# A streaming encoder step: low-rank pairs between the projections, and five of the six conditioning turns streamed later

## The chip, the core and the metric

The kernel runs on one core of one Trainium2 chip, in one launch. The metric is the device time of that core in microseconds (us), measured several times and given as the median of the runs.

## The reference, cut to what matters

One step of an encoder of two layers, for 256 prompt tokens and 32 sample tokens, 288 columns together, with a model width of 1024. Everything is float32. Layer 0 mixes tokens with an RWKV-7 recurrence, layer 1 with forgetting attention. Each layer ends with a mixture of 16 experts in 4 groups. A conditioning vector per sequence gives shift, scale and gate for every sub-layer:

```python
sh1, sc1, gt1, sh2, sc2, gt2 = split(silu(c) @ ada_w[l] + ada_b[l], 6)
h = x * (1 + sc1) + sh1
# layer 0: xx = previous row of h - h ; mix(i) = h + xx * mu[i]
r, k, v = mix(0) @ w_rkv[0], mix(1) @ w_rkv[1], mix(2) @ w_rkv[2]
w = low rank pair of mix(3) (tanh between) ; a = low rank pair of mix(4) ; g = low rank pair of mix(5)
# recurrence over tokens on r, decay(w), k, v, normed k, a ; group norm ; * g ; @ w_o
# layer 1: K, V = x @ kv_w ; Q = h @ b_wq ; attention ; @ b_wo
x = layer_norm(ALPHA * x + gt1 * y)
h = x * (1 + sc2) + sh2 ; y = experts(h) ; x = layer_norm(ALPHA * x + gt2 * y)
```

`ada_w` is 2 x 1024 x 6144. Shift and scale of a sub-layer are wanted before it, its gate after it.

## The kernel before, in words

Activations lie in one SBUF array, `arena`, with the 1024 features as 8 groups of 128 partitions by 288 columns. Weights come in pieces of 2 MB: `ring` holds two (a **half** is 512 output columns of a projection). `project(mi, ...)` is a projection of 8 tiles. A tile is 128 output rows from 8 products of 128 x 128 by 288, and the hardware runs each float32 product as two records, so a tile is 16 records. Four PSUM banks take the tiles in turn, and ScalarE's `empty` copies them out. `tile_done` counts tiles over the whole kernel, `tile_free` the emptied ones. Projections 0, 1, 2 are r, k, v; 3 is `w_o`; 4, 5, 6 are K, Q, V of layer 1; 7 is `b_wo`.

The conditioning is 24 **slots** of 2 MB weights, four to a **turn**. A slot is 16 records on TensorE (L556, `ada_slot`), counted in `ada_done`. When the four of a turn are done, ScalarE copies a row block (`rows_of`, L1583), TensorE turns it (`ada_columns`, four transposes), and VectorE adds the bias (`parts`) and, where a scale is made, adds one (`one_more`). Turns 0 to 2 are layer 0, turns 3 to 5 layer 1; a turn gives two of the six parts of its layer in order, so turn 3 gives shift and scale of the attention, and turn 5 the last scale and gate of layer 1.

Before the change, turn 0 runs at the start. Turns 1 to 3 are threaded between the tiles of projections 0, 1 and 2. Turn 4 runs after the first layer norm, and turn 5 (L895 to L901) after the experts of layer 0. VectorE makes `h`, the six mixed inputs and all else that leads to the recurrence; the three low-rank pairs (L583, L594), the key norms (L602) and their broadcast (L610) follow the third projection.

The recurrence (`wkv`) is five chunks. Each of its products is a job in an order written out by hand, one list for each engine: `WKV_PE` (PE is TensorE), `WKV_DVE` (VectorE), `WKV_ACT` (ScalarE), `WKV_POOL` (GpSimd). A job of TensorE is 32 records (L641, L654); W, G and Y have one to three such terms (L648); KR is 32 records of double width (L685). The five chunks need 65 jobs on L641, 15 on L654, 33 terms on L648 and 5 of KR. PSUM banks are taken round robin.

All weight pieces are issued by SP on one queue, in program order, each behind its own wait. A wait of SP holds every issue that stands behind it. For a half the wait is the last tile of the half that it overwrites:

```python
def half(mi, j):
    ...
        sp.wait_ge(s["tile_done"], (mi - 1) * 8 + 4 * (j + 1))
    weights(mi * 2 + (ADA_SLOTS + j), j)
```

The experts come through four slots of 3 MB; a pair of further jobs follows for experts with more than 64 tokens; each layer has one such pair here. Their outputs go through memory (`zbuf`) and are read back on ScalarE's queue (L1748).

## Time and profile before

| | us |
|---|---|
| median of 3 runs | 1244.69 (1244.32 to 1246.96) |
| profiled execution, its own time | 1240.52 |
| its span, first to last instruction | 1238.9 |
| TensorE busy | 990.1 (80%) |
| VectorE, ScalarE, GpSimd busy | 322.6, 222.4, 134.0 |

TensorE has its matmuls in rows marked PE and its weight loads in rows marked PEld. Times are microseconds from the start of the span. A granted clock of 1.0 is TensorE's full clock, 2.4 GHz, and 0.5 is 1.2 GHz. Of the chain that ended last, TensorE holds 62% and transfers 25%.

### The profile page before, as it was taken

The page shows a single profiled execution, that of the slowest core. Times are in us where ns is not written, and L with a number is a line of the kernel's source. Part 1 is how long each engine was busy: PE and PEld are TensorE (multiplying, and loading weights), DVE is VectorE, ACT ScalarE, POOL GpSimd, SP SyncE. Part 2 cuts the span into 40 slices and gives each one's busy share as a digit, 9 for nine tenths or more (in the row PEclk, how much of TensorE's full clock was granted, in tenths as well). Part 3 has the DMA queues.
Part 4 walks back from the last instruction along what each step waited for, and adds up shares of the span by engine and source line. Part 5 has one row for each costly group of instructions (what it writes and reads, how often), then busy time and mean ns, then how long its engine had stood idle before and what let it go on. Part 6 is the DMA issues. An engine that isn't in the chain of part 4 may idle for free.

```text
span 1238.9 us, 18631 instructions
## 1 busy us (share of the span) xinstructions
PE 990.1 (80%) x7938; PEld 652.4 (53%) x7938; DVE 322.6 (26%) x842; ACT 222.4 (18%) x503; POOL 134.0 (11%) x152
## 2 busy tenths in 40 slices
PE   2499998999968928887766999999999971987845
PEld 0154775899845524444334775546456750543423
DVE  0501114655444331111134000211112143111115
ACT  0000115333312411110014111112111040211002
POOL 0000000220100025221111000000000003421110
PEclk9699998899988968998977998555555885999976
DMA  9999320000032585999952335210000017699931
GB/s 391 406 376 369 134 81 1 3 4 4 12 145 90 230 334 188 430 424 428 389 210 101 136 135 211 107 45 35 10 0 0 1 63 287 243 425 426 429 134 44
DMA packets 24826, 231.66 MB, mean 187 GB/s; under 512 B 6832, under 2 KB 7312, under 8 KB 14224
## 3 DMA queue, kind: packets, MB, share of 16 engines
q1 hardware_dynamic: 12096, 203.91, 40.3%
q0 software_dynamic: 9024, 17.20, 4.1%
q10 hardware_dynamic: 3632, 9.47, 2.1%
q8 instruction: 58, 0.95, 0.3%
q14 instruction: 16, 0.13, 0.0%
HBM read 224.56 MB, written 16.32 MB: 194 GB/s over the span
## 4 chain that ended last, share of the span: by engine, by line
PE 62%; DMA 25%; DVE 5%; ACT 3%; issue 3%; POOL 1%; ACTq 0%; SPq 0%; DVEq 0%; POOLq 0%
PE ps L527 19%; DMA arena<-in_experts 14%; PE ps L826 5%; PE ps L641 5%; DMA ring<-in_w 4%; PE ps L556 2%; PE ps L969 2%; PE ps L966 2%; PE ps L507 2%; PE ps L648 2%; DMA arena<-in_w 2%; PE ps L837 2%; PE ps L967 2%; PE ps L773 2%; DMA arena<-zbuf 1%
## 5 line engine op out<-in xcount | busy, mean ns | idle before, releaser
L527 PE MATMUL ps<-arena,ring 128*128 128x288 f32 (+1 forms) x1024 | 258.2, 414 | 5.7 <-DVE arena L1263 4.9
L527 PEld LDWEIGHTS ps<-arena,ring 128*128 128x128 f32 x1024 | 195.4, 193 | 73.8 <-issue 16.6
L826 PE MATMUL ps<-arena 128*64 128x256 f32 x1152 | 151.5, 422 | 41.9 <-DMA arena<-in_experts 41.7
L826 PEld LDWEIGHTS ps<-arena 128*64 128x64 f32 x1152 | 88.8, 152 | 96.8 <-DMA arena<-in_experts 38.4
L507 PE MATMUL ps<-con,arena 128*128 128x128 f32 (+3 forms) x254 | 60.2, 360 | 38.9 <-DVEq L1468 21.4
L507 PEld LDWEIGHTS ps<-con,arena 128*128 128x128 f32 (+3 forms) x254 | 36.5, 171 | 85.0 <-issue 35.1
L556 PE MATMUL ps<-arena,csil 128*32 128x512 f32 x304 | 42.1, 686 | 39.0 <-DMA arena<-in_w 22.8
L1412 DVE TENSOR_TENSOR arena<-arena,ps 128x128 f32<-128x128 f32 x36 | 10.4, 288 | 234.8 <-ACT arena L1713 234.8
L837 PE MATMUL ps<-arena 128*64 128x512 f32 x288 | 67.8, 593 | 1.6 <-DVE arena L1415 1.6
L641 PE MATMUL ps<-arena 64*64 64x64 f32 x1888 | 60.9, 218 | 4.0 <-DVE arena L1192 1.6
L507 PE MATMUL ps<-con,ring 128*128 128x128 f32 x144 | 23.4, 291 | 47.2 <-DMA ring<-hbuf,TBL 47.2
L641 PEld LDWEIGHTS ps<-arena 64*64 64x64 f32 x1888 | 58.6, 135 | 4.6 <-DVE arena L1192 1.7
L1595 ACT ACTIVATE arena<-ps 128x288 f32<-128x288 f32 (+1 forms) x48 | 19.7, 410 | 207.7 <-PE ps L527 207.7
L1898 POOL DMA_INDIRECT zbuf<-arena,TBL x32 | 32.1, 1004 | 173.3 <-DVE arena L1419 167.6
L507 PEld LDWEIGHTS ps<-con,ring 128*128 128x128 f32 x144 | 17.8, 150 | 50.1 <-issue 48.9
L1710 ACT ACTIVATE arena<-ps 128x512 f32<-128x512 f32 x36 | 21.3, 597 | 124.3 <-PE ps L507 121.7
L556 PEld LDWEIGHTS ps<-arena,csil 128*32 128x32 f32 x304 | 9.6, 119 | 61.4 <-issue 52.9
L1713 ACT ACTIVATE arena<-ps 128x128 f32<-128x128 f32 x36 | 10.0, 277 | 174.9 <-PE ps L826 174.9
L1875 POOL DMA_INDIRECT tbl<-ENT,SLOT x12 | 11.7, 975 | 269.9 <-DVEq L1377 266.9
L1277 DVE SCALAR_TENSOR_TENSOR arena<-ps,mod,arena 128x256 f32<-128x256 f32 x64 | 20.6, 363 | 64.6 <-PE ps L527 60.5
L1531 DVE TENSOR_REDUCE arena<-ps 128x1 f32<-128x128 f32 (+1 forms) x32 | 10.0, 353 | 104.9 <-PE ps L969 104.9
L1653 ACT ACTIVATE arena<-ps 128x512 f32<-128x512 f32 x44 | 26.0, 595 | 53.0 <-PE ps L641 45.9
(270 smaller groups left out, 1208.1 us busy)
## 6 DMA issues: line engine op xcount, KB each, us to landing
arena<-in_experts SPq DMA_DIRECT2D x36, 3072.0 KB, 18.1
ring<-in_w SPq DMA_DIRECT2D x21, 2048.0 KB, 7.9
arena<-in_w SPq DMA_DIRECT2D x19, 2048.0 KB, 12.3
arena<-zbuf ACTq DMA_DIRECT2D x8, 512.0 KB, 7.2
arena<-in_lora SPq DMA_DIRECT2D x1, 2560.0 KB, 32.0
hbuf<-arena ACTq DMA_DIRECT2D x4, 512.0 KB
arena<-in_ck POOLq DMA_DIRECT2D x4, 512.0 KB, 4.6
arena<-in_cv POOLq DMA_DIRECT2D x4, 512.0 KB, 5.0
```

The lines of the kernel that those rows point to most:

```text
L507: return nc.tensor.transpose(out, in_, ident[0:n, 0:n])
L527: last = mm(ps[:, tile % 4, 0:T], wslot[j][:, k, o * P:(o + 1) * P], rhs_at(k), start=k == 0, stop=k == KT - 1)
L556: last = mm(ps[32 * q:32 * q + 32, 4 + turn % 2, :], c2[:, 2 * j + k, :], w[:, k, q, :], start=j == 0 and k == 0, stop=j == ADA_TURN - 1 a ...
L641: last = mm(o, lhs[r, k, :], rhs[r, k, :], start=True, stop=True)
L648: last = mm(ps[r, bank, k * 64:(k + 1) * 64], lhs[r, k, :], rhs[r, k, :], start=n == 0, stop=n == len(terms) - 1)
L773: last = mm(ps[:, 4, 0:T], co("mean"), acts(ZB[n])[:, k, :], start=k == 0, stop=k == KT - 1)
L826: last = mm(ps[64 * j:64 * j + 64, 2 + b, 0:256], xselT[b][:, o:o + C], ewgu[slot][:, k, j * 256:(j + 1) * 256], start=k == 0, stop=k == K ...
L837: last = mm(ps[64 * n:64 * n + 64, 4 + b, :], hidT[b][:, f * C:(f + 1) * C], ewd[slot][:, f, n * 512:(n + 1) * 512], start=f == 0, stop=f ...
L966: mm(o, sel, nF[r16, 0:w], start=True, stop=False)
L967: mm(ps[:, b, c0 + w - P:c0 + w], ident, co("cmask"), start=False, stop=False, skip_group_check=True)
L1653: ins = Ac(B[dst], src, ACT.Copy, scale=-1.0 if product == "Bt" else 1.0)
L1898: Pl.indirect_dma_start(out=zbuf[layer], out_offset=bass.IndirectOffsetOnAxis(ap=idx, axis=0), in_=y, in_offset=None, bounds_check=4 * T - ...
```

## The change

The three low-rank pairs move between the projections: pair 0 after projection 0, pair 1 after projection 1, pair 2 after projection 2. The key norms and their broadcast move into projection 2 (behind its tiles 1 and 4). The mixed inputs are made in the order r, w, k, a, v, g. `h` is made by ScalarE, group by group, the differences by VectorE, and the two edge columns by GpSimd.

Of the conditioning turns only turn 0 stays ahead of the recurrence. Turns 1 and 2 become jobs inside it (`ada01` is slot 0 of turn 1), each slot loaded into `ring`'s first piece when the slot before it is done. Turn 3 takes the place after the first layer norm. Turns 4 and 5 run in projections 4, 5 and 6, one slot behind every third tile, through one 2 MB buffer. The three projections are no longer a loop, and the copy of `x` for it goes. The job lists of the recurrence are ordered anew, with the PSUM bank of each written beside it.

The diff, cut; `lora` and `key_norms` are shown as they are after.

```diff
-EARLY_TURNS = 4
+ADA_BANK, COL_BANK = (4, 7, 7, 4, 4, 5), (6, 7, 7, 6, 6, 7)
...
+    Vt0:0 Vt1:1 Bt0:2 ada01 L0:3 L1:4 Kt0:5 RB0:6 D20:0 KR0:1 D21:5 X20:3 W0:0 D40:6 X21:1 Kt1:2
+    D41:5 X40:3 D8T0:4 X41:0 D8T1:6 X80:2 ada11 X81:1 P160:5 KR1:3 X160:0 P161:6 ada21 P320:2 X161:1
+    W1:5 X320:3 P321:4 Bt1:0 U0:6 ada31 Y0:2 cols1 G0:1 L2:5 X321:3 RB1:4 Kt2:0 U1:6 D22:2 KR2:0
+    X22:3 Y1:4 D42:6 G1:5 L3:2 X42:0 D8T2:1 Vt2:3 Bt2:4 X82:6 D23:5 W2:0 P162:1 RB2:3 X23:4 X162:2
+    D43:6 Kt3:5 Vt3:0 P322:1 X43:3 D8T3:4 X322:2 KR3:5 U2:0 X83:1 Bt3:3 Y2:4 G2:2 ada02 P163:5 L4:6
+    W3:0 X163:1 D24:3 RB3:4 P323:2 X24:5 Kt4:0 X323:6 D44:1 ada12 U3:3 X44:4 D8T4:2 Y3:5 G3:0 X84:6
+    KR4:3 ada22 P164:1 Vt4:2 Bt4:5 X164:0 W4:6 P324:3 RB4:4 X324:1 U4:2 ada32 Y4:5 cols2 G4:0
...
+    vX40 vX41 vX80 X8T0 vX81 X8T1 KQ1 RK1 vX160 X16T0 vX161 X16T1 vX320 qx3 mod1 bx2 Sa0 S0 D2 vX321
...
+    vRB3 vX24 vX323 D4T4 vX44 Sa3 S3 vX84 X8T4 KQ4 RK4 vX164 X16T4 vRB4 vX324 mod2 Sa4 S4
...
+    vP160 vP161 vP320 vW1 e23 vP321 vBt1 vU0 rows1 vY0 e12 e32 e42 vKt2 vU1 vD22 vY1 e13 vD42 e33
...
+    vW3 vD24 vP323 vKt4 vD44 vU3 vD8T4 vY3 vP164 vVt4 vBt4 vW4 vP324 vU4 rows2 vY4
...
+        def ada_buf(turn, j):
+            if turn == 0:
+                return cut((6 * ACOL, 6 * ACOL + WCOL, 3 * ACOL, 11 * ACOL)[j], WCOL)
+            if turn == 3:
+                return (cut(3 * ACOL, WCOL), cut(12 * ACOL, WCOL), ring[:, 0:WCOL], ring[:, WCOL:2 * WCOL])[j]
+            return ring[:, 0:WCOL] if turn < 3 else cut(14 * ACOL, WCOL)
...
+            def ada_weights(turn, j):
+                sp.dma_start(ada_buf(turn, j), I["w"][turn * ADA_TURN + j]).then_inc(s[f"ada_in{j}"], 16)
+            for j in range(ADA_TURN):
+                ada_weights(0, j)
             for j in range(2):
-                ada_weights(j, j)
-            for j in range(2):
-                weights(2 + j, j)
+                weights(ADA_SLOTS + j, j)
             sp.dma_start(lw, I["lora"]).then_inc(s["lora_in"], 16)
...
+            for n in range(2, 6):
                 half(n // 2, n % 2)
...
+            sp.wait_ge(s["tile_done"], 20)
+            for turn in (1, 2):
+                for j in range(ADA_TURN):
+                    if turn > 1 or j:
+                        sp.wait_ge(s["ada_done"], turn * ADA_TURN + j)
+                    ada_weights(turn, j)
+            sp.wait_ge(s["ada_done"], 3 * ADA_TURN)
             half(3, 0)
             sp.wait_ge(s["prod_ready"], 1)
             sp.wait_ge(s["st_out"], 32)
             half(3, 1)
...
-                if layer == 0:
-                    sp.wait_ge(s["ada_done"], 4 * ADA_TURN + 3)
-                    late_weights(5, 0)
...
-                if layer == 0:
-                    for j in range(1, ADA_TURN):
-                        sp.wait_ge(s["dn_mm"], NE - 1 if j == 1 else NE)
-                        late_weights(5, j)
             moe_loads(0)
-            sp.wait_ge(s["ada_done"], 5 * ADA_TURN + 1)
             half(4, 0)
...
             sp.wait_ge(s["zsum"], 2)
             sp.wait_ge(s["o_over"], 2)
             half(4, 1)
-            with sp.Fori(5, 8) as i:
-                for j in range(2):
-                    half(i, j)
+            ada_weights(4, 0)
+            piece = 4 * ADA_TURN + 1
+            for n, pieces in ((10, 2), (11, 1), (12, 1), (13, 1), (14, 1), (15, 1)):
+                half(n // 2, n % 2)
+                for _ in range(pieces):
+                    sp.wait_ge(s["ada_done"], piece)
+                    ada_weights(piece // ADA_TURN, piece % ADA_TURN)
+                    piece += 1
+            assert piece == ADA_SLOTS
...
+            def lora(n):
+                c0, c1 = ((0, 64), (64, 128), (128, 256))[n]
+                pe.wait_ge(s["lora_in"], 16)
+                pe.wait_ge(s["mix_ready"], KT + 2 * n + 1)
+                if n:
+                    pe.wait_ge(s["lora2_act"], KT * n)
+                if n == 2:
+                    pe.wait_ge(s["kk_ready"], KT)
                 for k in range(KT):
+                    last = mm(ps[0:c1 - c0, 4 + n, 0:T], lora1[:, k, c0:c1], mixed(2 * n + 1)(k),
                               start=k == 0, stop=k == KT - 1)
                 last.then_inc(s["lora1_done"], 1)
+                w, rows = LORA2[n]
                 pe.wait_ge(s["lora1_act"], n + 1)
                 for k in range(KT):
                     c = n * KT + k
+                    if k >= 3:
                         pe.wait_ge(s["lora2_act"], c - 2)
                     mm(ps[:, 4 + c % 3, 0:T], w[0:rows, k * P:(k + 1) * P], lh[0:rows, n, :],
                        start=True, stop=True).then_inc(s["lora2_done"], 1)
...
+            def key_norms(tile):
+                if tile == 1:
                     pe.wait_ge(s["kk_sq"], 1)
                     hs = co("headsel").rearrange("p (k h) -> p k h", k=KT)
                     for k in range(KT):
+                        last = mm(ps[0:16, 7, 0:T], hs[:, k, :], acts(A_Y)[:, k, :],
                                   start=k == 0, stop=k == KT - 1)
                     last.then_inc(s["norm_mm"], 1)
+                if tile == 4:
+                    pe.wait_ge(s["norm_root"], 1)
+                    pe.wait_ge(s["lora2_act"], 2 * KT)
+                    for k in range(KT):
+                        if k >= 3:
+                            pe.wait_ge(s["kk_ready"], k - 2)
+                        mm(ps[:, 4 + k % 3, 0:T], hselT[:, k, :], rn[0:16, :], start=True, stop=True)\
+                            .then_inc(s["bc_mm"], 1)
+            project(0, mixed(0), ready="mix_ready")
...
+            project(1, mixed(2))
+            lora(1)
+            pe.wait_ge(s["mix_ready"], KT + 4)
+            project(2, mixed(4), then=key_norms)
+            lora(2)
...
-            with pe.Fori(0, 3) as i:
-                project(i + 4, lambda k: arena[:, bass.ds(i * ACOL + k * T, T)], loads=(3, 2))
+            pe.wait_ge(s["h_ready"], H0 + 2 * KT)
+            def conditioning(mi):
+                def then(tile):
+                    n = (mi - 4) * 8 + tile
+                    if n % 3 == 2:
+                        piece = 4 * ADA_TURN + n // 3
+                        ada_slot(piece // ADA_TURN, piece % ADA_TURN)
+                    if n == 13:
+                        ada_columns(4)
+                return then
+            project(4, lambda k: X[:, k, :], then=conditioning(4))
+            project(5, lambda k: Hh[:, k, :], then=conditioning(5))
+            project(6, lambda k: X[:, k, :], then=conditioning(6))
+            pe.wait_ge(s["f_neg"], 1)
+            ada_columns(5)
...
+            dve.sem_inc(s["mod_go"], 1)
+            XX = acts(A_XX)
+            def mix(n):
+                i = MIXES[n]
                 for k in range(KT):
+                    if n == 0:
+                        dve.wait_ge(s["h_ready"], k + 1)
+                        for a, b in STREAMS:
+                            did(V.tensor_tensor(XX[:, k, a + 1:b], Hh[:, k, a:b - 1], Hh[:, k, a + 1:b], ALU.subtract))
+                        settle()
+                        dve.wait_ge(s["xx_edge"], k + 1)
                     last = V.scalar_tensor_tensor(cut((11 + n % 3) * ACOL + k * T, T), XX[:, k, :],
+                                                  v(f"mu{i}", k), Hh[:, k, :], ALU.mult, ALU.add)
+                    if n == 0:
+                        last.then_inc(s["mix_ready"], 1)
+                if n:
+                    last.then_inc(s["mix_ready"], 1)
+            for n in range(3):
+                mix(n)
+            dve.wait_ge(s["tile_done"], 8)
+            mix(3)
+            dve.wait_ge(s["lora1_done"], 1)
+            mix(4)
...
+            dve.sem_inc(s["decay_ready"], 1)
+            dve.wait_ge(s["tile_done"], 16)
+            mix(5)
+            dve.wait_ge(s["tile_free"], 16)
+            dve.wait_ge(s["mix_ready"], KT + 5)
...
+                if name == "mod":
+                    parts(i)
+                    if i == 2:
+                        dve.wait_ge(s["mod_ready"], 3 * ADA_TURN)
+                        one_more((0, 4))
+                    return
                 B, (t0, n) = SETS[i % 2], wkv_tokens(i)
...
-                    parts(4)
+                    parts(3)
+                    dve.wait_ge(s["mod_ready"], 4 * ADA_TURN)
+                    one_more((1, 1))
...
-            parts(5)
-            dve.wait_ge(s["mod_ready"], ADA_SLOTS)
-            one_more((1, 4))
...
+            parts(4)
+            parts(5)
+            dve.wait_ge(s["mod_ready"], ADA_SLOTS)
+            one_more((1, 4))
             dve.wait_ge(s["tile_free"], 56)
...
+            def modulate(first, layer, comp):
+                for k in range(KT):
+                    if first is not None:
+                        act.wait_ge(s["x_ready"], first + k + 1)
+                    for st, (a, b) in enumerate(STREAMS):
+                        last = Ac(Hh[:, k, a:b], X[:, k, a:b], ACT.Identity, scale=m(layer, comp + 1, k, st),
+                                  bias=m(layer, comp, k, st))
...
+            empty(0, lambda k: acts(A_R)[:, k, :])
+            lora_evac(0)
+            empty(1, lambda k: acts(A_K)[:, k, :])
+            lora_evac(1)
+            act.wait_ge(s["norm_inv"], 1)
+            Ac(rn[:], rn[:], ACT.Sqrt).then_inc(s["norm_root"], 1)
+            act.wait_ge(s["lora2_act"], 16)
+            for k in range(KT):
+                last = Ac(acts(A_Y)[:, k, :], acts(A_A)[:, k, :], ACT.Identity, scale=v("k_a", k),
+                          bias=omka[:, k:k + 1])
+            last.then_inc(s["ka_ready"], 1)
+            empty(2, lambda k: acts(A_V)[:, k, :])
...
+            act.wait_ge(s["decay_ready"], 1)
+            act.wait_ge(s["tile_done"], 24)
+            for job in WKV_ACT[0:3]:
+                wkv(job)
+            lora_evac(2)
             act.wait_ge(s["pre_ready"], 1)
...
-                    rows_of(5)
...
+            empty(4, lambda k: acts(A_KO)[:, k, :])
+            empty(5, lambda k: acts(A_Q)[:, k, :], rows_of, {3: 4})
+            empty(6, lambda k: acts(A_VO)[:, k, :], rows_of, {7: 5})
...
+            XX = acts(A_XX)
+            for k in range(KT):
+                pool.wait_ge(s["h_ready"], k + 1)
+                Pl.tensor_scalar(XX[:, k, 0:1], Hh[:, k, 0:1], -1.0, None, ALU.mult)
+                Pl.tensor_tensor(XX[:, k, TP:TP + 1], v("shift", k), Hh[:, k, TP:TP + 1], ALU.subtract)\
+                    .then_inc(s["xx_edge"], 1)
```

## Rows read from the trace of the kernel before

**Rows 1.** The page, its span in 40 slices: granted clock in tenths.
```profile
PEclk9699998899988968998977998555555885999976
```

**Rows 2.** Windows: length, TensorE busy us (records), granted clock, DMA share, GB/s.
```profile
284.00:306.00 22.00, 22.00 (x729) 1.00 0.02 4
...
332.00:348.00 16.00, 11.79 (x367) 1.00 0.02 3
```

**Rows 3.** Timeline of the start: start, us, engine, line, operation, [idle before].
```profile
31.03 3.62 PE L556 MATMUL ps<-ring,csil 128*32 128x512 f32 x16 [2.98 <-DMA ring<-in_w]
...
36.90 4.33 DVE L1086 TENSOR_SCALAR arena<-arena,mod 128x256 f32<-128x256 f32 x16
```

**Rows 4.** The chain, in order of time: start, us, what.
```profile
59.58 1.85 PE ps L556 x16
...
140.92 38.80 PE ps L527 x160
179.73 11.99 PE ps L583 x48
192.30 4.12 PE ps L594 x16
196.41 3.98 PE ps L602 x16
...
229.69 0.93 PE ps L641 x32
...
235.29 1.75 PE ps L685 x32
```

**Rows 5.** Timeline, both edges of the recurrence.
```profile
224.16 0.46 DVE L1147 TENSOR_TENSOR arena<-arena 128x288 f32<-128x288 f32 x1
...
347.45 0.43 PE L648 MATMUL ps<-ring,arena 64*64 64x64 f32 x8
...
349.73 3.52 DVE L1233 SCALAR_TENSOR_TENSOR arena<-arena,vec 128x288 f32<-128x288 f32 x8 [3.13 <-DMA out_pwkv<-arena]
```

**Rows 6.** Timeline, work of ScalarE that moves or that changes place.
```profile
206.67 4.24 ACT L1620 ACTIVATE arena<-arena,omka,vec 128x288 f32<-128x288 f32 x8
...
216.45 1.28 ACT L1634 ACT_TABLE_LOAD   x1
...
653.79 6.48 ACT L1686 ACTIVATE arena<-arena,mod 128x256 f32<-128x256 f32 x16 [1.31 <-DVE arena L1298]
```

**Rows 7.** Two 2 MB pieces issued back to back by SP, by line.
```profile
L395 SPq DMA_DIRECT2D ring<-in_w x1: 328/328/328, 353.3 to 353.3; - x1
...
DMA to landing us min/median/max: 7.9/7.9/7.9
L436 SPq DMA_DIRECT2D arena<-in_w x1: 432/432/432, 353.7 to 353.7; - x1
...
DMA to landing us min/median/max: 12.4/12.4/12.4
```

**Rows 8.** Timeline, end of layer 0's experts; last two: chain, reading back, both layers.
```profile
566.70 0.45 SPq L436 DMA_DIRECT2D ring<-in_w  x1
...
573.66 8.44 SPq L447 DMA_DIRECT2D arena<-in_experts  x2
...
584.00 5.36 PE L826 MATMUL ps<-arena 128*64 128x256 f32 x32 [2.85 <-DMA arena<-in_experts]
...
604.33 5.36 PE L826 MATMUL ps<-arena 128*64 128x256 f32 x32 [4.27 <-DMA arena<-in_experts]
...
622.45 10.89 DMA arena<-zbuf
...
1201.11 7.40 DMA arena<-zbuf
```

**Rows 9.** K, Q, V in the chain; then the timeline behind it.
```profile
668.44 93.13 PE ps L527 x384
...
762.36 0.46 DVE L1513 TENSOR_SCALAR arena<-arena 128x576 f32 x1 [85.19 <-ACT arena L1595]
```

More of the change, by code:

```diff
@@ L104 @@
 WKV_PE = """
-    Vt0 Vt1 Bt0 L0 Kt0 L1 Kt1 Bt1 D20 KR0 D21 X20 W0 D40 X21 RB0 D41 X40 D8T0 X41 D8T1 X80 KR1 P160
-    X81 W1 X160 P161 RB1 X161 P320 P321 X320 X321 U0 U1 G0 Y0 G1 L2 Y1 Kt2 D22 KR2 L3 X22 Vt2 D42
-    Bt2 D23 W2 X42 D8T2 X23 RB2 X82 D43 Kt3 Vt3 P162 X43 D8T3 X162 KR3 P322 X83 Bt3 X322 RB3 P163 U2
-    X163 G2 Y2 W3 L4 P323 Kt4 Vt4 X323 D24 KR4 X24 U3 D44 Bt4 G3 X44 D8T4 Y3 X84 W4 P164 RB4 X164
-    P324 X324 U4 G4 Y4
+    Vt0:0 Vt1:1 Bt0:2 ada01 L0:3 L1:4 Kt0:5 RB0:6 D20:0 KR0:1 D21:5 X20:3 W0:0 D40:6 X21:1 Kt1:2
@@ L129 @@
+WKV_PE = [job.split(":")[0] for job in WKV_PE]
+ASIDE = ("ada0", "ada1", "ada2", "ada3", "rows", "cols", "mod")
 class Turns:
@@ L134, in __init__ @@
         for job in jobs:
-            self.at[job] = len(self.at) + 1
-        self.all = len(jobs)
+            if job[:-1] not in ASIDE:
+                self.at[job] = len(self.at) + 1
+        self.all = len(self.at)
     def after(self, i, *names):
@@ L142, with emptied, wkv_before @@
 PE_TURN, DVE_TURN, ACT_TURN, POOL_TURN = Turns(WKV_PE), Turns(WKV_DVE), Turns(WKV_ACT), Turns(WKV_POOL)
-EMPTIED = {"L": ("wkv_dve", "E32"), "KR": ("wkv_dve", "RK"), "RB": ("wkv_dve", "vRB"), "G": ("wkv_dve", "S"),
+EMPTIED = {"L": ("wkv_dve", "E32"), "KR": ("wkv_dve", "RK"), "RB": ("wkv_dve", "vRB"),
            **{n: ("wkv_dve", "v" + n) for n in ("X2", "X4", "X8", "X16", "X32")},
            **{n: ("wkv_act", "v" + n) for n in ("Vt", "Bt", "Kt", "D2", "D4", "D8T", "P16", "P32", "W", "U", "Y")}}
-def wkv_banks():
-    bank, before, last, at = {}, {}, {}, 0
-    for job in WKV_PE:
-        wide = 2 if job[:-1] == "KR" else 1
-        if wide == 2 and at % 8 == 7:
-            at += 1
-        bank[job] = at % 8
-        before[job] = [last[b] for b in range(at % 8, at % 8 + wide) if b in last]
-        for b in range(at % 8, at % 8 + wide):
+def emptied(job):
+    name, i = job[:-1], int(job[-1])
+    if name == "G":
+        return "wkv_dve", DVE_TURN.after(i, "S" if i == 1 else "Sa")
+    signal, evac = EMPTIED[name]
+    return signal, (DVE_TURN if signal == "wkv_dve" else ACT_TURN).after(i, evac)
+def wkv_before():
+    before, last = {}, {}
+    for job, b0 in BANK.items():
+        banks = range(b0, b0 + (2 if job[:-1] == "KR" else 1))
+        before[job] = sorted({last[b] for b in banks if b in last})
+        for b in banks:
             last[b] = job
-        at += wide
-    return bank, before
-BANK, BEFORE = wkv_banks()
+    return before
+BEFORE = wkv_before()
 def build(nc, I, O):
@@ L529, in project @@
                         last.then_inc(s["tile_done"], 1)
-                        if turn and o == 1 and 1 < turn + j <= EARLY_TURNS:
-                            ada_columns(turn + j - 1)
+                        if then:
+                            then(tile)
             pe.wait_ge(s["csil_ready"], 1)
@@ L539, in ada_slot @@
             def ada_slot(turn, j):
-                slot = ADA_TURN * turn + j
-                if turn in late:
-                    buf, name, loads = late[turn][j]
-                    pe.wait_ge(s[name], 16 * loads)
-                elif turn == 0 and j >= 2:
-                    pe.wait_ge(wready[j - 2], 16)
-                    buf = ring[:, (j - 2) * WCOL:(j - 1) * WCOL]
-                else:
-                    pe.wait_ge(s[f"ada_in{j % 2}"], 16 * (slot // 2 if turn else 1))
-                    buf = aslot[j % 2]
+                pe.wait_ge(s[f"ada_in{j}"], 16 * (turn + 1))
+                if turn in (2, 4, 5) and j == 0:
+                    pe.wait_ge(s["mod_ready"], turn * ADA_TURN)
+                buf = ada_buf(turn, j)
                 w = buf.rearrange("p (k q n) -> p k q n", k=2, q=4)
@@ L618, in product @@
                 name, i = job[:-1], int(job[-1])
+                if name == "cols":
+                    ada_columns(i)
+                    return
+                if name[:3] == "ada":
+                    ada_slot(i, int(name[3]))
+                    return
                 B, bank = SETS[i % 2], BANK[job]
                 for prev in BEFORE[job]:
-                    signal, evac = EMPTIED[prev[:-1]]
-                    turn = DVE_TURN if signal == "wkv_dve" else ACT_TURN
-                    pe.wait_ge(s[signal], turn.after(int(prev[-1]), evac))
+                    signal, count = emptied(prev)
+                    pe.wait_ge(s[signal], count)
                 def dve_did(*names):
```

238 lines of the change are left out of this document (70 added, 168 removed).

## The prediction

> **What bounds the kernel now.** I read the page first, then windows, then the chain, and then the timeline wherever the change adds or takes away work. In dense stretches TensorE is busy through the whole window at the full clock, 2.4 GHz, and transfers hardly run: 22.00 of 22.00 us in the recurrence [rows 2]. Only its end has holes, 11.79 of 16.00 [rows 2]. The three projections K, Q, V stand in the chain as one piece of TensorE, 384 records in 93.13 us [rows 9]. The experts of layer 0 are bound by their weights: TensorE waits for them before each gate product [rows 8]. In attention the granted clock is half, 1.2 GHz [rows 1]; nothing of the change lies inside it. So every record of TensorE taken from a dense stretch counts in full, every record put into one costs in full, and a transfer costs nothing until TensorE stands at its wait.
>
> **Start of the kernel.** The four pieces of turn 0 are issued in the order of before, so the last slot still starts at 31.03 and VectorE could still start on `h` at 36.90 [rows 3]. ScalarE now makes `h`: 16 instructions took it 6.48 [rows 6], 0.81 a group. VectorE follows with two differences and a mix, each no longer than its 0.46 for 288 columns [rows 5]; GpSimd's two one-column operations have no row and lie beside these. Tile 0 of projection 0 takes its groups as they come. The last group is ready at 44.2 if ScalarE paces it (0.8 + 8 x 0.81 after 36.9, rounded) and at 48 if VectorE does at 1.3 a group. I take 1.05 a group, tile 0 finished at 47.0, and 1.7 more since the next records begin at half clock: 48.7.
>
> From there TensorE is dense. A tile is 3.88 (160 records, ten tiles, in 38.80) [rows 4], and 23 are left: 89.2. A low-rank pair is 4.0 for its first product (11.99 / 3), 0.6 for ScalarE between, and 4.12 for its second [rows 4]: three make 26.2. The key norms are 3.98 [rows 4]. The broadcast has VectorE between its products at about 0.97 a group, two operations of 0.46 [rows 5], of which TensorE waits for six: 5.6. Sum: 48.7 + 89.2 + 26.2 + 4.0 + 5.6 = 173.7, and 0.3 for waits: 174.0. Everything else is cover. Mixes, scans and the key's square lie under projections 1 and 2. ScalarE's root and its 4.24 [rows 6] lie under tiles 2 and 3 of projection 2; by my count they end 0.5 before tile 4 wants a free bank, so this cover is thin, and each us it is short costs one. The exponentials and two table loads of 1.28 [rows 6] lie under the first product of pair 2.
>
> Before, VectorE let the recurrence go at 224.6 [rows 5]. This part gives **-50.7**. It is twelve slots less, the loads that held them, and the chain of norm, root and broadcast no longer laid end to end.
>
> **The recurrence.** Work of TensorE: 65 + 15 + 33 jobs or terms at 0.93 and 5 at 1.75 [rows 4], 113.8. Before, it ran from 224.7 to 347.9 [rows 5], so 9.4 was idle or cold, 4.2 of it in the last 16 us [rows 2]. Added are eight slots at 1.85 [rows 4], 14.8, and two sets of transposes, 1.3: 129.9. The slots share one buffer, so each load is issued when the slot before is done and lands 7.9 later [rows 7]. Behind `ada11` stand X81, P160, KR1, X160, P161, which is 4 x 0.93 + 1.75 = 5.5: TensorE waits 2.4. Behind `ada21` stand seven jobs, 6.5: 1.4. The other gaps are over 9. In the tail the new order leaves one bare hand-over (X324 to U4, ScalarE's or VectorE's 0.6 and its signals, 0.9), as `ada22` and `ada32` fill others. With 1.5 for what I don't see, the recurrence takes 136.1 instead of 123.2: **+12.9**. Nothing at all of the idle time could be filled (+17), or all but the loads (+10).
>
> G4 is now the last job, and VectorE may not go on before the state made from it is in memory. Before, 96 records (2.8) of Y4 stood behind G4, so from G4's end to L1233 it was 4.6 and from the last product 1.9 [rows 5]. **+2.7**.
>
> Turn 3 takes the very place that turn 4 had: nothing.
>
> **Experts of layer 0.** The first piece of turn 5 stood in the queue ahead of the two further experts (566.70, then 573.66) [rows 8]. A 2 MB piece takes the queue 4.9: the second of a pair lands at 353.7 + 12.4, the first at 353.3 + 7.9 [rows 7]. The last gate product waited for its expert, 4.27 [rows 8], so it comes 4.9 earlier. Reading back took 10.89 here, beside the pieces of turn 5 and of K, and 7.40 in layer 1 without them [rows 8]: 3.5. Together **-8.4**. The slots of turn 5 themselves lay under the reading back and gave nothing.
>
> **K, Q, V: the step that decides.** One slot stands behind tiles 2, 5, 8, ..., 23. SP has one queue, and its list is: half 10, pieces 17 and 18, half 11, piece 19, half 12, 20, half 13, 21, half 14, 22, half 15, 23. Half 10 waits for tile 3, each next one for four tiles more, so half 15 waits for tile 23, the last. A piece behind a half is issued with it and lands 12.9 after the tile's end, 12.8 by the pair and 0.1 for the signal [rows 7]. What TensorE has to do until then:
> slot 17 wanted behind tile 5, two tiles, 7.8: waits 5.1. Slots 18, 19 are issued after a slot and have three tiles, 11.6, against 7.9: nothing. Slot 20 lands 12.9 after tile 11 and is wanted 14.2 after: nothing. Slot 21, two tiles: 5.1. Slot 22, one tile, 3.9: 9.0. Slot 23, no tile: 12.9.
> After a wait of 2.98 the slot at 31.03 took 3.62, against 1.85 in a dense stretch [rows 3, 4]; waits of 2.85 and 4.27 were followed by slow records too [rows 8]. So slots 16, 18, 19, 20 cost 1.85 each (7.4) and 17, 21, 22 cost 3.62 (10.9). With the waits (19.2) and one set of transposes (0.7) the stage is 38.2 longer: **+38.2**.
>
> The last slot is worse, since VectorE's `parts(5)` now stands ahead of the staging for attention. Before, staging began at 762.36, 0.8 after the last record [rows 9]. After, it is 12.9 for the load, 3.6 for the slot, 0.7 for ScalarE's rows, 0.8 for the transposes, 0.8 for the bias and the added one: 18.8, so 18.0 more, and 0.5 as attention starts at half clock: **+18.5**. Waiting with VectorE is ScalarE, for the transposes of V.
>
> The Trainium skill's page "TensorE: Matmul & The Clock Gate", section "HAM oscillation", says that a matmul stage broken by waits for transfers falls back to the slow clock and starts cold each time; the trace agrees, and without it the sum would be about 7 lower. "DMA: Bandwidth & Descriptors", section "Where 436 GB/s comes from", has memory bind a core at about 358 GB/s; by that estimate a 2 MB piece would take 5.9 and each of the four pairs would cost 1.0 more, +4. The trace differs, 4.9, and decides.
>
> **Sum.** -50.7 + 12.9 + 2.7 - 8.4 + 38.2 + 18.5 = +13.2. The profiled execution's own time is 1240.5, and so 1253.7; the median of the runs shown is 4.2 higher, 1244.7, and so **1258**.
>
> **Rivals.** *Nearly the forecast, but the late loads cost less*: the clock stays up over the 5 us waits, and the waits of the recurrence are covered, -8.8: 1249, with the start 2 better 1247. Near no change. Against it stand the slow records after 2.98 [rows 3].
> *Faster*: the second piece of each pair lands with the first. Then slots 17 and 21 find their data and stay fast (2 x 6.7), slot 22 and the hand-over wait 5.0 less each: -23.4, 1235. It decides from some 2.7 saved at each of four pairs. The pair's 7.9 and 12.4 speak against it [rows 7]. A second way to this side is attention at the full clock for part of its time; rows 1 show half throughout, and the change leaves its instructions alone.
> *Slower still*: the new lists of the recurrence leave bare hand-overs as the old tail did, 4.2 in 16 us [rows 2], two or three times over, or ScalarE is late for tile 4: +8 to +12, 1268. For it speaks that eight slots move every list; against it that slots are themselves cover.
>
> **Chances and range.** The forecast as it stands (1250 to 1264) 0.58; slower still 0.14; slower, but under 1250, 0.07; no change 0.08; faster by the pairs 0.06, by attention's clock 0.03, by a better start and recurrence than I can see 0.04. A measurement of this kernel can tell about 0.2%, 2.5 us. So slower 0.79, same 0.08, faster 0.13. The range goes to the near edges of the other cases: 1245 to 1270; the forecast's own is 1250 to 1264.
>
> **What would show it.** First product of the recurrence near 174; its last near 310. Waits of TensorE behind `ada11` and `ada21` for a piece in `ring`. The experts' last weights 5 earlier in their stage. In K, Q, V four idle stretches of TensorE ended by a transfer, 5, 5, 9 and 13 long, each followed by slow records, and VectorE's first staging 18 to 19 after the last tile. The prediction is wrong if pieces 17, 21, 22 or 23 are there when wanted, or if tile 4 of projection 2 waits.

## The result and the profile after

The changed kernel takes 1263.9 us (median of four, 1261.3 to 1268.5), the kernel before beside it 1244.5 (1238.7 to 1247.0): a ratio of 1.017, 95% interval [1.012, 1.021]. It is slower, inside the range, 6 us above the 1258 forecast. A second measurement of the unedited change, in the experiments, gives 1258.9 and 1.012 [1.009, 1.016].

The profiled executions differ by more, 1268.5 against 1240.5, because the one of after is the slowest of its four and the one of before among its fastest. The stages of these two, cut where one record of each can be matched, add up to their 28.0:

| stage | before | after | difference | forecast |
|---|---|---|---|---|
| start to the recurrence's first product | 224.7 | 174.55 | -50.2 | -50.7 |
| recurrence, with the state's write-out | 125.0 | 155.3 | +30.3 | +15.6 |
| from there to the first gate product | 121.2 | 121.4 | +0.2 | 0 |
| experts of layer 0, reading back | 165.3 | 156.5 | -8.8 | -8.4 |
| layer norm 1 up to K, Q, V | 32.3 | 34.0 | +1.7 | 0 |
| K, Q, V | 93.1 | 133.4 | +40.2 | +38.2 |
| last tile to attention's first product | 2.3 | 19.7 | +17.4 | +18.5 |
| attention and all behind it | | | -2.8 | 0 |

The granted clock over the span, to be read beside [rows 1]; again at or near half in attention, slices 26 to 31:

```profile
PEclk9899999999889689988688987565555796899886
```

The start, in the timeline. Tile 0's groups follow each other at 1.0 us, as `h` is made and mixed:

```profile
39.25 4.65 PE L521 MATMUL ps<-arena,ring 128*128 128x288 f32 x10 [3.37 <-DVE arena L1106]
44.15 0.75 PE L521 MATMUL ps<-arena,ring 128*128 128x288 f32 x2 [0.26 <-DVE arena L1106]
...
174.48 2.08 PE L658 MATMUL ps<-con,arena 64*64 64x64 f32 x64
```

The recurrence is where the difference is not the forecast's. First the chain behind the first two slots (start, us, what), where TensorE waits for a piece twice:

```profile
201.28 8.80 DMA ring<-in_w
...
210.13 3.61 PE ps L540 x16
...
213.76 8.66 DMA ring<-in_w
...
222.46 2.46 PE ps L540 x16
```

Then windows of it (length, busy us and records of TensorE, weight loads, VectorE, ScalarE and GpSimd, then granted clock, DMA share, GB/s). Where no piece is on its way TensorE is busy 24.93 of 25.00, as in [rows 2]. Where pieces are, it is busy 21.84 of 25.00, and there it waits for no data:

```profile
250.00:275.00 25.00, 24.93 (x769) 23.57 (x764) 12.35 (x18) 8.31 (x15) 1.56 (x2) 1.00 0.02 5
275.00:300.00 25.00, 21.84 (x673) 19.76 (x670) 8.31 (x14) 5.59 (x10) 3.22 (x3) 1.00 0.49 181
```

The timeline of these shows what the idle time is. TensorE stops in the middle of a job of 32 or 64 records, all of whose operands are there. "issue" means that it waited for nothing the profile shows:

```profile
185.34 1.79 PE L689 MATMUL ps<-ring 64*64 64x128 f32 x29 [0.96 <-issue]
...
284.07 1.32 PE L645 MATMUL ps<-arena 64*64 64x64 f32 x38 [1.23 <-issue]
...
298.83 0.97 PE L652 MATMUL ps<-arena 64*64 64x64 f32 x27 [1.93 <-issue]
```

By groups over the recurrence (busy, mean ns, idle before): the largest group of products is as long as before, 219 against 218 ns. In the stretch above neither the clock (1.00) nor an operand is missing; the slots are slow where TensorE stood before them (718 on average; a warm one has 592 to 598):

```profile
L645 PE MATMUL ps<-arena 64*64 64x64 f32 x1888 | 63.0, 219 | 3.4 <-issue 2.5 <-DVE arena L1211 0.9
...
L540 PE MATMUL ps<-ring,csil 128*32 128x512 f32 x128 | 18.9, 718 | 5.4 <-DMA ring<-in_w 5.4
```

The granted clock is 0.50, TensorE's lower level of 1.2 GHz, in three stretches of it (window, length, TensorE busy, clock, DMA share, GB/s). The first two begin in the slots that had waited for a piece; the third follows a pause of 1.04 and a wait for VectorE of 0.87, with no wait for a piece before it:

```profile
210.10:213.40 3.30, 3.27 (x16) 0.50 0.02 5
223.80:227.10 3.30, 3.30 (x50) 0.50 0.43 94
315.90:319.20 3.30, 3.30 (x31) 0.50 0.02 5
```

VectorE goes on at 329.79, 4.4 after the last product (forecast 4.6) [rows 5]:

```profile
329.79 3.52 DVE L1243 SCALAR_TENSOR_TENSOR arena<-arena,vec 128x288 f32<-128x288 f32 x8 [2.87 <-DMA out_pwkv<-arena]
```

Experts of layer 0: the last gate product now waits 1.62, not 4.27, and reading back took 8.66 instead of 10.89 [rows 8]:

```profile
580.48 3.67 PE L830 MATMUL ps<-arena 128*64 128x256 f32 x32 [1.62 <-DMA arena<-in_experts]
```

```profile
596.18 8.66 DMA arena<-zbuf
```

K, Q, V and the hand-over: four slots find their piece missing, and each then takes 3.3 to 3.6 us instead of 1.9. In place of the one piece of TensorE in [rows 9] the timeline shows

```profile
672.05 1.94 PE L540 MATMUL ps<-arena,csil 128*32 128x512 f32 x8 [5.07 <-DMA arena<-in_w]
...
735.11 3.64 PE L540 MATMUL ps<-arena,csil 128*32 128x512 f32 x16 [5.06 <-DMA arena<-in_w]
...
759.51 3.64 PE L540 MATMUL ps<-arena,csil 128*32 128x512 f32 x16 [8.72 <-DMA arena<-in_w]
```

(the first is cut at a window's edge; it has 16 records too), then the slot behind the last tile at 787.54, and attention's first product:

```profile
794.67 1.51 PE L508 MATMUL ps<-con,arena 128*128 128x128 f32 x6 [2.39 <-DVEq L1528]
```

SP's own timeline shows why: the half that waits for the last tile, and the piece for the slot behind that same tile issued after it:

```profile
775.02 0.33 SPq L409 DMA_DIRECT2D ring<-in_w  x1
775.39 0.43 SPq L418 DMA_DIRECT2D arena<-in_w  x1
```

### The profile page after: what moved, and what is told of

The parts are those of the page before. It is cut to its first block, busy times and chain, and to the rows that moved or that the text cites. A ratio compares the mean times of both kernels' runs of the same rounds, so it can differ in the third digit from the quotient of the medians.

```text
span 1266.9 us, 18543 instructions
## 1 busy us (share of the span) xinstructions
PE 996.5 (79%) x7938; PEld 650.0 (51%) x7938; DVE 318.2 (25%) x837; ACT 231.8 (18%) x521; POOL 138.3 (11%) x168
## 4 chain that ended last, share of the span: by engine, by line
PE 62%; DMA 24%; DVE 6%; issue 3%; ACT 3%; POOL 1%; ACTq 0%; SPq 0%; DVEq 0%; POOLq 0%
PE ps L521 18%; DMA arena<-in_experts 13%; DMA arena<-in_w 6%; PE ps L830 6%; PE ps L645 4%; PE ps L540 4%; PE ps L508 3%; PE ps L652 2%; PE ps L980 2%; PE ps L977 2%; PE ps L841 2%; PE ps L978 2%; PE ps L777 2%; PE ps L1013 1%; DMA ring<-in_w 1%
## 5 line engine op out<-in xcount | busy, mean ns | idle before, releaser
L521 PE MATMUL ps<-arena,ring 128*128 128x288 f32 x1024 | 262.3, 417 | 10.6 <-DVE arena L1273 5.7
L830 PE MATMUL ps<-arena 128*64 128x256 f32 x1152 | 147.6, 414 | 38.0 <-DMA arena<-in_experts 37.5
L540 PE MATMUL ps<-arena,csil 128*32 128x512 f32 x224 | 37.4, 803 | 53.7 <-DMA arena<-in_w 53.7
L1619 ACT ACTIVATE arena<-ps 128x288 f32<-128x288 f32 x48 | 19.4, 408 | 195.5 <-PE ps L521 195.5
L1710 ACT ACTIVATE arena<-arena 128x288 f32<-128x288 f32 x32 | 11.9, 442 | 143.7 <-DVE arena L1297 143.7
```

The lines of the kernel that those rows point to most:

```text
L521: last = mm(ps[:, tile % 4, 0:T], wslot[j][:, k, o * P:(o + 1) * P], rhs_at(k), start=k == 0, stop=k == KT - 1)
L540: last = mm(ps[32 * q:32 * q + 32, ADA_BANK[turn], :], c2[:, 2 * j + k, :], w[:, k, q, :], start=j == 0 and k == 0, stop=j == ADA_TURN - 1 ...
L830: last = mm(ps[64 * j:64 * j + 64, 2 + b, 0:256], xselT[b][:, o:o + C], ewgu[slot][:, k, j * 256:(j + 1) * 256], start=k == 0, stop=k == K ...
```

## The experiments

Three theories stood over the recurrence's unforeseen 14.7 us. **A:** waits for late pieces and their cold records, cured by other places of the slots. **B:** a 2 MB transfer on its way stops TensorE inside its jobs, whatever waits there are. **C:** the new order of jobs makes the pauses. For K, Q, V the theory is the prediction's, that SP's order of transfers makes the stage slow; its rival is that slots cost as much in any order.

**SP's list in K, Q, V reordered**: each piece is issued when its buffer is free, no longer behind the next half.

```
-            for n, pieces in ((10, 2), (11, 1), (12, 1), (13, 1), (14, 1), (15, 1)):
-                half(n // 2, n % 2)
-                for _ in range(pieces): ...
+            for step in "p17 h10 p18 h11 p19 h12 p20 p21 h13 p22 h14 p23 h15".split():
+                n = int(step[1:])
+                if step[0] == "h": half(n // 2, n % 2)
+                else: sp.wait_ge(s["ada_done"], n); ada_weights(n // ADA_TURN, n % ADA_TURN)
```

> The changed kernel with only SP's list in K, Q, V reordered: 17, half 10, 18, half 11, 19, half 12, 20, 21, half 13, 22, half 14, 23, half 15. My theory (the late pieces cost the stage 19.2 of waits and 5.1 of slow records, and the hand-over to attention 12.9 and 1.8): every piece lands before its slot, K, Q, V takes 93.1 + 7 x 1.85 + 0.7 = 107 instead of 133.4, staging starts about 5 after the last tile instead of 18, and the time falls by 38 to 40, to about 1225. Rival (the slots' place in a dense stage costs, not their lateness: the stage is about as long with the pieces on time): it falls by less than 15.

Measured: 1225.8, ratio 0.985 [0.983, 0.987]; faster than the kernel before. By groups over K, Q, V and the timeline of its end, no record waits for a transfer, all slots are warm (598 ns), and the stage takes 108.0 (634.85 to 742.86) instead of 133.4:

```profile
L520 PE MATMUL ps<-arena,ring 128*128 128x288 f32 x384 | 95.3, 408 | 0.0
L539 PE MATMUL ps<-arena,csil 128*32 128x512 f32 x128 | 15.4, 598 | 0.0
```

```profile
742.86 1.92 PE L539 MATMUL ps<-arena,csil 128*32 128x512 f32 x16
745.61 0.63 PE L507 MATMUL ps<-con,arena 128*128 128x128 f32 x4 [0.82 <-issue]
748.63 0.85 PE L507 MATMUL ps<-con,arena 128*128 128x128 f32 x6 [2.39 <-DVEq L1527]
```

The hand-over is 5.8. So the queue's order was worth 25.4 in the stage and 13.9 behind it. Seven slots and a set of transposes make the stage 14.9 longer than before, which is their work (7 x 1.85, 0.7) and little else. The prediction's theory is shown.

**Slots spread over the recurrence** (theory A): `ada11` to behind W0, `ada21` to behind X81, `ada31` ahead of U0.

```
- ... W0:0 D40:6 ... X80:2 ada11 X81:1 P160:5 ... P161:6 ada21 P320:2 ... U0:6 ada31 Y0:2
+ ... W0:0 ada11 D40:6 ... X80:2 X81:1 ada21 P160:5 ... P161:6 P320:2 ... ada31 U0:6 Y0:2
```

> The changed kernel with only the places of three slots in TensorE's list of the recurrence moved: ada11 from behind X80 to behind W0, ada21 to behind X81, ada31 to ahead of U0, so that 9 to 10 us of jobs lie between any two. Theory A (the chain of one buffer's loads makes the recurrence long): the 5.4 of waits for a piece and some 3.5 of slow records behind them go, the recurrence takes about 142 instead of 150.8, and the time falls by 8 to 10. Theory B (most of what I did not forecast are the pauses inside jobs, ended by nothing that the profile shows): these stay as they are, about 5 in sum; the fall is the same, but no more than it. Rival C (the new order of all lists is at fault): less than 4.

Measured: 1257.9, ratio 1.012 [1.008, 1.015]. The waits for pieces are gone, but six pauses inside jobs, 6.5 us, stand in the same stage, whose products take 144.4 where theory A had 142 (148.8 with the state's write-out). I first read this as a gain of 6, against 1263.9. The unedited change, measured again, had 1258.9: the gain that can be seen is 1, not 8 to 10. Theory A accounts for little.

**No loads in turns 1 and 2**: the slots multiply what lies in the ring, and wait for nothing. Left out is the right content of these two turns, so only the recurrence's time is to be read.

```
                     if turn > 1 or j:
                         sp.wait_ge(s["ada_done"], turn * ADA_TURN + j)
-                    ada_weights(turn, j)
```

> The changed kernel without the eight loads of turns 1 and 2 in the recurrence; the eight slots stay and read what lies in the ring, so turns 1 and 2 of the conditioning come from other weights. Only the recurrence is to be read. Theory B (a load of 2 MB holds up the instruction packets of TensorE, and it pauses inside a job): the pauses of 1 to 2 us inside jobs are gone together with the waits for pieces, and the recurrence takes 131 to 135 instead of 150.8. Rival C (the new order of the lists leaves these holes): the four pauses stay, and it takes 140 or more.

Measured: 1245.4. The stage takes 137.6 instead of 155.3, the products in it 133.0, with no pause at all, in the same order of jobs:

```profile
L645 PE MATMUL ps<-arena 64*64 64x64 f32 x1888 | 60.6, 218 | 0.9 <-DVE arena L1211 0.9
...
L540 PE MATMUL ps<-ring,csil 128*32 128x512 f32 x128 | 15.4, 598 | 0.0
```

Theory C falls. The transfers cost 17.7 in the profiled execution of the change, and 14.6 in that of its second measurement (152.2); I had foreseen 3.8.

**The kernel before without the 12 slots of turns 1 to 3** (left out are their conditioning rows and loads).

```
+                if 0 < turn < EARLY_TURNS:
+                    pe.sem_inc(s["ada_done"], 1)
+                    return
```

> The kernel before without the records and the loads of the twelve slots of turns 1 to 3; their rows are taken from turn 0's bank, so this conditioning is not the reference's. Only the start is to be read. By my sums twelve slots are 22, their loads and the wait for the first half some 10, and the rest of the 50 is the move of the low-rank pairs, norms and broadcast: the first product of the recurrence comes at 190 to 195 instead of 224.7. Rival (the loads alone bound the start, and the moved pairs give next to nothing): it comes at 175 to 180. Second rival (the pairs give most of the gain): 205 or later.

Measured: 1207.2. The recurrence starts at 188.1 instead of 224.7, where I had expected 190 to 195. So 36.7 of the 50.2 gained at the start are the slots and their loads; the rest, 13.5, is by subtraction the moved pairs, norms and broadcast, and `h` made by ScalarE, which no run separates. Twelve slots cost the old kernel 36.7 at the start; eight of them, with the new order's later write-out of the state (2.5), cost the new one 30.3.

**Only loads, in the kernel before** (theory B alone): its recurrence has no pieces, no slots and, in its profile, no pause that ends by "issue". Seven, then fourteen transfers of 2 MB rewrite half of the ring with what lies there; TensorE waits for none of them before projection 3.

```
+            for r, jobs in enumerate((3, 21, 26, 33, 62, 73, 80)):   # or range(3, 100, 7)
+                sp.wait_ge(s["wkv_mm"], jobs)
+                if r: sp.wait_ge(s["again"], 16 * r)
+                sp.dma_start(ring[:, 0:WCOL], I["w"][ADA_SLOTS + 6]).then_inc(s["again"], 16)
```

> The kernel before, whose recurrence has no weight transfer. Added are seven transfers of one 2 MB piece, issued at products 3, 21, 26, 33, 62, 73 and 80 of the recurrence's schedule; they rewrite the first half of the ring with what already lies there (the first half of projection 3's weights), TensorE waits for none of them until projection 3, and no slot, wait or order of jobs is changed. Theory B (a 2 MB transfer holds up TensorE's own stream of instructions, so that it stops inside jobs): four to seven pauses of about 1 to 2 us inside jobs, ended by nothing that the profile shows; the recurrence takes 5 to 8 us more than its 125.0 and the kernel 1250 to 1253. Rival C (the new lists of jobs make the pauses): no pauses and no difference beyond 2 us.

> As the run before with fourteen transfers, one at every seventh product of the schedule, twice the dose. Theory B: about twice the loss of the seven, 10 to 16 us more in the recurrence, the kernel at 1255 to 1261. Rival C: no pauses, within 2 us of the kernel before. Where seven cost something and fourteen no more, the place and not the number of transfers would decide.

Measured: 1262.4 for seven, ratio 1.013 [1.008, 1.018]; 1274.9 for fourteen, 1.025 [1.019, 1.031]. The stage takes 143.0 and 157.1 instead of 125.0: +18.0 and +32.1, or 2.6 and 2.3 a transfer. I had expected a third to a half of that; the direction is theory B's and the dose answers. For seven, by groups (busy, mean ns, idle before), the "issue" parts of all groups add up to 12.4 of the 18.0; TensorE's busy time is 5.6 longer, 124.0 against 118.4:

```profile
L647 PE MATMUL ps<-arena 64*64 64x64 f32 x1888 | 65.1, 223 | 7.9 <-issue 4.0 <-DVE arena L1199 1.6 <-ACT arena L1660 1.5
...
L660 PE MATMUL ps<-con,arena 64*64 64x64 f32 x288 | 12.7, 248 | 6.5 <-issue 4.2 <-DVEq L1156 2.2
L654 PE MATMUL ps<-ring 64*64 64x64 f32 x160 | 10.2, 218 | 1.5 <-issue 1.5
L660 PE MATMUL ps<-con,ring 64*64 64x64 f32 x192 | 7.7, 229 | 2.4 <-issue 2.4
```

In the chain with fourteen, three of them in 20 us:

```profile
247.21 2.05 issue
249.26 3.96 PE ps L647 x127
253.85 1.98 issue
...
264.26 1.47 issue
```

**The seven pieces' bytes as 28 paced quarters**: 0.5 MB each, at every third or fourth product, one after another.

> The kernel before with the same bytes as the run of seven reloads (14 MB into the first half of the ring, contents unchanged), but as 28 transfers of 0.5 MB, one at every third or fourth product of the recurrence, so that none has more than some 1.2 us of traffic. Seven whole pieces made the recurrence 143.0 us long instead of 125.0, in 2 MB bursts of 4.9 us. If what holds TensorE up is the burst (its instructions wait behind a piece that fills every queue for 4.9 us), the pauses vanish with it: 125 to 130 us, the kernel within 4 of before. If it is the amount of traffic, the loss stays near 18: 140 to 145 us, the kernel near 1262.

Measured: 1249.4, ratio 1.005 [1.002, 1.007]; the stage takes 134.9, +9.9 where whole pieces cost 18.0, between my two cases. Windows over the whole stage (length, TensorE busy, clock, DMA share, GB/s), whole pieces first:

```profile
228.60:371.50 142.90, 124.00 (x3776) 0.96 0.30 110
```

```profile
224.40:359.30 134.90, 124.24 (x3776) 0.94 0.38 116
```

Pauses by "issue" fell from 12.4 to 4.4 us; the extra busy time stayed (5.9). So most of the pausing goes with the bursts. The extra busy time is for the most part the granted clock. All of these profiles begin the recurrence at 0.50 for 4 to 5 us. After that it stays at 1.00 to the end in the kernel before; with whole pieces it falls to 0.50 twice, at the ends of pauses of 2.75 and 2.61; with quarters once and for longer, in the waits of the tail, which there follow a pause of 1.05. The kernel before has these waits too, without a pause ahead of them, and keeps its clock. The windows are of the kernel before, of whole pieces (two) and of quarters:

```profile
339.00:349.70 10.70, 7.18 (x224) 1.00 0.08 28
...
270.80:274.20 3.40, 3.40 (x66) 0.50 0.70 212
315.20:318.60 3.40, 3.26 (x62) 0.50 0.03 10
...
345.10:355.30 10.20, 8.20 (x144) 0.50 0.18 53
```

At half clock a record takes twice as long (3.6 us a slot against 1.85), so by my estimate half of the busy time in these stretches is lost: 3.3 of the 5.6 with whole pieces, 4.1 of the 5.9 with quarters.

**Both edits; then slots earlier in K, Q, V; then its controls.** The first joins the reordered list with the spread. The second also puts slots behind tiles 0, 3, ..., 21 and the transposes behind tiles 11 and 22, with SP's list and ScalarE's rows moved to match; of this the cut shows one line:

```
-                    if n % 3 == 2:
+                    if n % 3 == 0:
```

The third (old list) undoes the spread in the second, and the fourth (paced) loads the eight pieces of the recurrence as paced quarters. The last is the unedited change again.

> The changed kernel with both earlier edits: the queue's list in K, Q, V with each conditioning piece issued as soon as its buffer is free, ahead of the half behind it, and ada11, ada21, ada31 spread over the recurrence. If the two losses are separate, the gains add: 1225.8 less 6, 1219 to 1221. If the second only moved a loss on to later stages, it stays at 1225 to 1227.

> As the run before, but in K, Q, V the slots stand behind tiles 0, 3, ..., 21 instead of 2, 5, ..., 23, and the transposes of the last turn behind tile 22, so that the conditioning's sums are made while tile 23 is still multiplied. The hand-over to attention loses the slot, ScalarE's rows, the transposes and the sums, 1.9 + 0.7 + 0.6 + 0.8 us laid end to end, of which the slot and the transposes only move into the stage: 2 to 3 us less than the run before, 1217 to 1218. Rival: the conditioning's sums are no longer behind, but the staging waits for ScalarE's emptying of the last tile anyway, and nothing is gained.

> As the early-slots kernel, but with ada11, ada21 and ada31 where the change put them. The run with the spread list and the second run of the unedited change were 1257.9 and 1258.9, so the spread that I counted at 6 us may be worth nothing: then this kernel is at 1224 to 1226, its waits for pieces (3 to 6 us) in place of some of the pauses. If the spread is worth its 6 us after all, it is at 1229 to 1231.

> As the early-slots kernel (1224.5, recurrence 150.0 us), but the eight pieces loaded for the recurrence come as four transfers of 0.5 MB each, the later three held back by the count of finished products (the last one five products ahead of its slot where slots are nine to eleven products apart, three products apart where there is room). In the kernel before, the same bytes in 28 paced quarters cost 9.9 us where seven whole pieces cost 18.0. The slots leave little room for pacing, so I expect a third of the loads' cost back: recurrence 144 to 148, kernel 1219 to 1222. Rival: the last quarter is now late for its slot more often than a pause is saved, the recurrence takes 150 to 154 and the kernel is no faster than 1224.

> The changed kernel once more, unedited, beside the kernel before, to see how far its profiled execution (own time 1268.5, recurrence 155.3 us, the slowest of its four) stands for it. Two edited kernels with the same or the spread list of jobs had 150.0 and 148.8 to 150.2 in the recurrence. If the 155.3 was that execution's own bad luck, this profile shows 149 to 153 and an own time near 1263; if the list makes it, 154 to 156.

| kernel | us | ratio to before | recurrence | 
|---|---|---|---|
| reordered list | 1225.8 | 0.985 [0.983, 0.987] | 150.0 |
| and spread | 1226.8 | 0.986 [0.983, 0.989] | 150.2 |
| and early slots | 1224.5 | 0.983 [0.979, 0.986] | 150.0 |
| early slots, old list | 1228.1 | 0.986 [0.981, 0.991] | 150.4 |
| early slots, spread, paced quarters | 1221.7 | 0.981 [0.976, 0.986] | 147.8 |
| the change again | 1258.9 | 1.012 [1.009, 1.016] | 152.2 |

The spread is worth nothing that shows: where the waits for pieces go (3.9 us in the old list), pauses come (7.3 us with the spread, 5.1 in the old list). Early slots shorten the hand-over from 5.8 to 2.3 but put their slot and transposes into the stage (110.6 against 108.0), net 0.9 and not 2 to 3. Pacing takes 2.2 off the recurrence, the near edge of what was expected. The first five kernels of the table beat both the change and the kernel before; among them the intervals overlap, and the paced one's lead isn't certain. The change again: 152.2 is the profile's, so the 155.3 was partly that execution's own.

## Why the prediction was right, and where a term was off

**Start, -50.7: right** (-50.2). The groups of tile 0 at 1.0, the dense middle and the free bank at tile 4 of projection 2 are as worked out; the stage ends 0.5 late.

**The recurrence, +12.9: mis-sized.** Its products took 150.8, not 136.1. Without the loads they take 133.0, against my 136.1 less 3.8 of waits, 132.3. So the work, the order and the tail were right, and the term that failed is "loads 2.4 + 1.4": I priced a transfer only by what waits for it. It measured 17.7, and 14.6 in the second measurement. Of the 17.7, the waits were 5.4 (pieces landed 8.7 after their issue, not 7.9), the pauses inside jobs 5.4 and the slots' slow records 3.5. The other 3.4 is longer busy time of the products, of which by the same estimate some 1.5 is the half clock around the second and third slow slot; the rest I can't place. The prediction's sentence that "a transfer costs nothing until TensorE stands at its wait" is what the runs refute: seven transfers that nobody waits for cost 18.0. It rested on [rows 2], where transfers hardly ran, which is no evidence on what they do. Both measured times lie in the forecast's own range; the rival that had a longer recurrence, "slower still", had the wrong mechanism: neither bare hand-overs nor a late ScalarE.

**State's write-out, +2.7: right** (4.4 after the last product, so +2.5). **Turn 3: right.** **Experts, -8.4: right in sum** (-8.8), by terms that made up for each other: the last gate product comes 4.1 earlier (forecast 4.9), reading back is 2.2 shorter (forecast 3.5), and 2.4 lie between, not forecast, of which 1.7 is that this product's 32 records take 3.67 instead of 5.36 after the shorter wait. **Layer norm:** 1.7 not foreseen: in two places 16 records took 6.6 to 6.7 instead of 5.4 and 5.7. That TensorE comes colder to the first of them without turn 5's slots fits, but no run shows it.

**K, Q, V, +38.2: right** (+40.2). The waits are 5.07, 5.06 and 8.72 for 5.1, 5.1 and 9.0, the cold slots 3.64 for 3.62; slots 18, 19 and 20 waited for nothing. The other 2 us lie in the tiles (96.5 busy instead of 93.3); with all slots warm, in the reordered list, they still take 95.3, so only part of it can be the cold clock. **Hand-over, +18.5: right** (+17.4; the wait 12.55 for 12.9). That these two come from SP's order, and not from the slots, is shown by the reordered list.

The Trainium skill's page "TensorE: Matmul & The Clock Gate", section "HAM oscillation", says that waits for transfers make a stage fall back to the slow clock; the trace agrees at all four waits: the slots behind them take 3.3 to 3.6 us instead of 1.9. The Trainium skill's page "DMA: Bandwidth & Descriptors", section "Where 436 GB/s comes from", has memory bind a core at about 358 GB/s; slices of the profile after stand at 425 to 428, and the waits came out without the 4 us that its figure would have added.

The sum, 13.2, lies below the medians' 19.4 and 14.5 and the profiled 28.0; against the profiled one what is missing is the loads' term, 13.9. That the second measurement comes within 1.3 of the sum is luck. In its profile the recurrence is 27.2 longer instead of 15.6, while attention and all behind it, the same work in both kernels, is 6.9 shorter than in the profile before; over the fourteen profiles that last stretch takes 468.1 to 477.5, whatever the edit.

## What to carry to other kernels

A transfer under dense TensorE work of small products isn't free, even when nothing waits for it: price it from a window in which transfers do run, or measure it alone in the old kernel. In a queue with one order, look for each entry at what the entries ahead of it wait for; a piece behind a transfer that waits for the last tile is late by its whole landing, and moving it in the list was worth 33 to 38 us of some 1260, by the two measurements of the change. When the profiled execution is the slowest of four, measure the kernel again beside its edits before crediting an edit with the difference.

## What the runs showed of the hardware that was not expected

TensorE stops inside jobs for up to 2.8 us beside 2 MB pieces, though operands and clock are there. With these stops and the half clock behind some of them, a piece costs 2.3 to 2.6 us in the kernel before. What TensorE lacks is its own instructions. They come through a queue that over the recurrence moves 31 packets, 0.51 MB, in the profile after, beside the pieces' 16.78 MB:

```profile
q1 hardware_dynamic: 1152, 16.78, 29.1%
q8 instruction: 31, 0.51, 1.4%
```

In the recurrence of the kernel before that is one packet for 126 records (30 for 3776), and they land 3.9 us apart (median). In K, Q, V of the reordered kernel, where the records are long, it is one for 125 (4 for 500), and no pause stands there beside 13 pieces:

```profile
q1 hardware_dynamic: 1728, 25.17, 60.6%
...
q8 instruction: 4, 0.07, 0.2%
```

The traces have the time of each packet, and they tie the pauses to them. Eleven of the profiles have transfers in the recurrence. In these, 69 pauses end by "issue", and every one of them ends 1.2 to 1.7 us after a packet of this queue has landed. In the run of seven, the packet that ends the pause of 2.75 lands 7.3 us after the one before it, with a piece on its way nearly all that time. First the 6 us between them, with no packet of instructions, then the pause:

```profile
q1 hardware_dynamic: 91, 1.46, 69.9%
...
q1 hardware_dynamic: 53, 0.62, 54.2%
q8 instruction: 1, 0.02, 2.1%
```

With fourteen whole pieces, the packets that end pauses land 6.0 to 7.2 us after the one before, with quarters 4.1 to 5.2, which fits their shorter pauses. Each packet takes 0.9 to 1.5 us, with or without pieces; it is its start that comes late. No run changed the instruction stream alone.

The Trainium skill's page "Runtime: NRT & Kernel Launch", section "Instruction fetch mechanics", says that instructions come in blocks of 16 KiB fetched ahead through a transfer queue, at a cost mostly hidden. The trace agrees on the packets' size (0.51 MB / 31); "mostly hidden" held only without other traffic. The same section gives TensorE a store of 128 KiB, eight such blocks; at one block in 3.9 us that is, as an estimate, some 31 us of work, so a burst of 5 us should never be felt. The trace differs: TensorE goes on 1.2 to 1.7 us after the late block, so nothing else lay ready. Why so little is ahead of it, and what makes up the remaining 2 us or so of longer records beside the pieces, stays open.
